# An adaLN decoder layer on eight cores: order of the first norm's sums, inversions, weight splits and scales

**Trace summary.** How to read it: one execution, slowest core, us unless ns; L and a number is a source line. 1 busy time by engine, 2 the same in 40 slices (tenths; PEclk the granted TensorE clock), 3 DMA queues, 4 the chain that set the end, 5 groups by cost and what they waited for, 6 DMA issues and landing times.

```text
span 944.3 us, 10688 instructions; the slowest of 8 cores (938.8 to 944.3 us)
## 1 busy us (share of the span) xinstructions
PE 898.9 (95%) x3946; PEld 718.2 (76%) x3946; DVE 695.8 (74%) x969; ACT 377.6 (40%) x613; POOL 157.2 (17%) x111
## 2 busy tenths in 40 slices
PE   6589999999999999999999999999998999989995
PEld 2368888888888888888888887888887874658884
DVE  3798867858677586786767877678568877379976
ACT  5334116142341432414234142241445445378874
POOL 0000741121311212112121121212216200000000
PEclk9699999999999999999999999999999999999999
DMA  8784111352340422503325034241123529239992
GB/s 255 231 281 144 35 67 51 84 179 71 107 157 23 162 85 96 172 22 117 129 90 176 25 111 134 90 142 37 45 91 111 179 99 306 87 126 314 338 323 101
DMA packets 35943, 127.31 MB, mean 135 GB/s; under 512 B 4098, under 2 KB 5298, under 8 KB 35380
## 3 DMA queue, kind: packets, MB, share of 16 engines
q1 hardware_dynamic: 35748, 126.11, 40.9%
q0 software_dynamic: 144, 0.52, 0.1%
HBM read 126.09 MB, written 2.11 MB: 136 GB/s over the span
## 4 chain that ended last, share of the span: by engine, by line
PE 79%; DVE 11%; DMA 4%; issue 2%; ACT 2%; SPq 1%; POOL 0%; DVEq 0%; POOLq 0%; ACTq 0%
PE ps L780 21%; PE ps L781 21%; PE ps L782 21%; PE ps L1223 6%; PE ps L1240 3%; DMA w_raw<-wstream_in 2%; DVE mod_raw L1790 1%; PE ps L1160 1%; DVE op_lo L1843 1%; DMA x<-xT_in 1%; PE ps L970 1%; PE ps L1088 1%; DVE tt L1880 1%; DVE w_lo L2230 1%; DVE h_lo L1887 1%
## 5 line engine op out<-in xcount | busy, mean ns | idle before, releaser
L1958 DVE SCALAR_TENSOR_TENSOR x<-ps,gate_v,x 128x512 f32<-128x512 f32 x176 | 129.2, 747 | 44.5 <-PE ps L782 44.0
L1340 ACT ACTIVATE op_hi<-s_sums 128x512 fp32r<-128x512 f32 x72 | 44.5, 628 | 206.0 <-PE ps L782 84.9
L780 PE MATMUL ps<-u_lo,op_hi 128*128 128x512 f32 x288 | 112.4, 390 | 0.5 <-DVE u_lo L2016 0.5
L780 PE MATMUL ps<-h_lo,op_hi 128*128 128x512 f32 x288 | 112.2, 390 | 0.2 <-DVE op_lo L1843 0.2
L781 PE MATMUL ps<-u_hi,op_lo 128*128 128x512 f32 x288 | 112.1, 389 | 0.0
L782 PE MATMUL ps<-u_hi,op_hi 128*128 128x512 f32 x288 | 112.1, 389 | 0.0
L782 PE MATMUL ps<-h_hi,op_hi 128*128 128x512 f32 x288 | 112.1, 389 | 0.0
L781 PE MATMUL ps<-h_hi,op_lo 128*128 128x512 f32 x288 | 112.0, 389 | 0.0
L1843 DVE TENSOR_TENSOR op_lo<-s_sums,op_hi 128x512 fp32r<-128x512 f32 x72 | 59.6, 838 | 47.5 <-ACT op_hi L1340 47.3
L1843 DVE TENSOR_TENSOR op_lo<-w_raw,op_hi 128x512 fp32r<-128x512 f32 x90 | 72.8, 809 | 19.0 <-ACT op_hi L1340 17.9
L780 PE MATMUL ps<-t_lo,op_hi 128*128 128x512 f32 x216 | 84.0, 389 | 0.0
(11 more groups left out here) (257 smaller groups left out, 1799.2 us busy)
## 6 DMA issues: line engine op xcount, KB each, us to landing
w_raw<-wstream_in SPq DMA_DIRECT2D x91, 512.0 KB, 5.3
raw_h<-wstream_in SPq DMA_DIRECT2D x51, 512.0 KB, 14.0
late_raw<-w_modT_in SPq DMA_DIRECT2D x48, 512.0 KB, 3.4
mod_raw<-w_modT_in SPq DMA_DIRECT2D x24, 512.0 KB, 7.7
x<-xT_in SPq DMA_DIRECT2D x8, 512.0 KB, 9.5
wo_hi<-wo_in SPq DMA_DIRECT2D x1, 3072.0 KB, 13.4
line_dram<-line_row SPq DMA_DIRECT2D x1, 1536.0 KB, 13.5
w_uq<-uq_in SPq DMA_DIRECT2D x1, 1024.0 KB, 7.3
```

Source lines behind the costliest of these rows:

```text
L780: pe.matmul(psum, wh, al, start=start, stop=False, **group)
L1340: act.activation(op_hi[:, m % RING, :], op_source(i, m), ACT.Copy).then_inc(hi_split, 1)
L1958: dve.scalar_tensor_tensor(out=x[:, d, half(h)], in0=ps[:, down_bank(i, n), :], scalar=gate_v[:, 0, d:d + 1], in1=x[:, d, half(h)], op0=AL ...
```

**Old kernel.**

| | us |
|---|---|
| time, median of 3 (range) | 946.56 (945.86 to 947.49) |
| the profiled execution's own time | 946.1 |
| its span, slowest core (all cores) | 944.3 (938.8 to 944.3) |
| TensorE matmuls busy | 898.9 (95%) |
| VectorE busy | 695.8 (74%) |
| ScalarE busy | 377.6 (40%) |
| HBM read | 126.09 MB |

**Computes.**

```python
def rms_norm(x, g):
    y = xf * lax.rsqrt(jnp.mean(xf * xf, axis=-1, keepdims=True) + EPS)
    return y * g
def modulate(h, shift, scale):
    return h * (1 + scale) + shift
def swiglu(h, w_gate, w_up, w_down):
    return (jax.nn.silu(h @ w_gate) * (h @ w_up)) @ w_down

mod = jax.nn.silu(c) @ w_mod + b_mod              # 9 vectors of 1024: shift, scale, gate, three times
h = modulate(rms_norm(x, norm_ffn1), sh1, sc1)
x = x + 0.5 * g1 * swiglu(h, ffn1_gate, ffn1_up, ffn1_down)     # D 1024, D_FF 2816
h = modulate(rms_norm(x, norm_mix), sh2, sc2)
x = x + g2 * token_mixing(h, ...)                 # sliding-window GQA and latent attention
h = modulate(rms_norm(x, norm_ffn2), sh3, sc3)
x = x + 0.5 * g3 * swiglu(h, ffn2_gate, ffn2_up, ffn2_down)
out = rms_norm(x, norm_final)                     # x: (1, 1024, 1024) f32
```

**Patch.** VectorE adds the squares of both halves before it inverts either; both square roots are taken after the last square, and both inversions follow the first column of the modulation. The first weight tile's high part is made right behind the square roots, and its low part at the head of the norm; the second weight tile is split between the scaling of the two halves of chunk 0 and their low parts. `first_scale` goes from VectorE to ScalarE: it takes the sum times the gain plus a bias that VectorE has made once, (b + 1) times gain. The load of ScalarE's Silu table goes from ahead of the copies of `r_sb` to behind chunk 2. In chunk 0 the two scaled tiles stand together, then the two low parts. The hunks left out declare semaphores and let the second and third norm share three semaphores.

```diff
@@ -319,6 +319,8 @@
         square_added = sem("square_added")
         first_totaled = sem("first_totaled")
         r_copied = sem("r_copied")
+        scale_bias_ready = sem("scale_bias_ready")
+        first_scaled = sem("first_scaled")
         sum_used = sem("sum_used")
         raw_landed = [sem(f"raw_landed{j}") for j in range(RAW)]
         hi_split = sem("hi_split")
@@ -1362,6 +1361,13 @@
                 act.activation(h_hi[:, c, half(h)], tt[:, n % 2, :], ACT.Identity,
                                bias=mod[:, 3 * KC * s + 2 * c:3 * KC * s + 2 * c + 1]).then_inc(n_hi, 1)
 
+            def first_scale(c):
+
+                act.wait_ge(scale_bias_ready, 1)
+                act.wait_ge(mod_summed, 2 * c + 2)
+                act.activation(scale_v[:, 0, c:c + 1], mod_sum[:, 2 * c + 1:2 * c + 2], ACT.Identity,
+                               bias=scale_bias[:, c:c + 1], scale=gain(0)[:, c:c + 1]).then_inc(first_scaled, 1)
+
             def first_shift(c):
                 act.wait_ge(mod_summed, 2 * c + 1)
                 act.activation(mod[:, 2 * c:2 * c + 1], mod_sum[:, 2 * c:2 * c + 1], ACT.Identity,
@@ -1415,22 +1421,24 @@
                 for c in range(KC):
                     first_square(0, c)
                 for c in range(KC):
-                    if c == KC - 2:
-                        deviation(0, D, (first_totaled, 1))
                     first_square(1, c)
-                deviation(1, D, (first_totaled, 2))
-                load_table(ACT.Silu, 3)
+                for h in range(NH2):
+                    deviation(h, D, (first_totaled, h + 1))
+                hi_part(0, None)
                 for h in range(NH2):
                     act.wait_ge(r_ready, h + 1)
                     act.activation(r_sb[:, h, :], ps[:, r_bank(h), :], ACT.Copy).then_inc(r_copied, 1)
                 for c in range(KC):
+                    first_scale(c)
                     first_shift(c)
+                    if c == 0:
+                        hi_part(1, None)
                     for h in range(NH2):
                         shifted(0, h, c)
-                        if c == 0:
-                            hi_part(h, None)
                     if c in (1, 2):
                         hi_part(c + 1, None)
+                    if c == 2:
+                        load_table(ACT.Silu, 3)
 
             def first_step():
                 for f in range(FPI):
@@ -1803,14 +1811,6 @@
             def shift(s, c):
                 n = 3 * KC * s + 2 * c
                 return mod[:, n:n + 1]
-
-            def first_scale(c):
-
-                n = 2 * c + 1
-                dve.wait_ge(mod_summed, n + 1)
-                step(dve.scalar_tensor_tensor(out=scale_v[:, 0, c:c + 1], in0=mod_sum[:, n:n + 1],
-                                              scalar=scale_bias[:, c:c + 1], in1=gain(0)[:, c:c + 1],
-                                              op0=ALU.add, op1=ALU.mult))
 
             def first_gate():
@@ -1901,18 +1901,22 @@
 
             def first_norm():
 
+                lo_part(0)
                 for c in range(KC):
-                    first_scale(c)
+                    dve.wait_ge(first_scaled, c + 1)
                     for h in range(NH2):
                         scaled_tile(0, h, c)
-                        if c == 0:
-                            lo_part(h)
-                        else:
+                        if c > 0:
                             early_modulation()
-                        shifted_lo(0, h, c)
+                        elif h == 1:
+                            lo_part(1)
+                        if c > 0:
+                            shifted_lo(0, h, c)
                     if c in (1, 2):
                         lo_part(c + 1)
                     if c == 0:
+                        for h in range(NH2):
+                            shifted_lo(0, h, c)
                         early_modulation()
                         early_modulation()
@@ -2315,13 +2319,13 @@
             dve.tensor_tensor(line[:], ps[0:SWA_HEADS, 7, 0:LINE], line[:], ALU.add).then_inc(line_added, 1)
             dve.wait_ge(const_landed, 16)
             dve.wait_ge(small_landed, 16)
-            step(dve.tensor_scalar(scale_bias[:], bmod[:, 0:GATE_AT].rearrange("p (c t) -> p c t", t=2)[:, :, 1],
-                                   1.0, None, ALU.add))
-            invert(0)
+            dve.scalar_tensor_tensor(out=scale_bias[:], in0=bmod[:, 0:GATE_AT].rearrange("p (c t) -> p c t", t=2)[:, :, 1],
+                                     scalar=1.0, in1=gain(0), op0=ALU.add, op1=ALU.mult).then_inc(scale_bias_ready, 1)
             add_squares(1)
-            invert(1)
             dve.wait_ge(c_ready, 1)
             early_modulation()
+            for h in range(NH2):
+                invert(h)
             early_modulation()
             first_norm()
             first_step()
```

More of the change, by code:

```diff
@@ L420, in build @@
         x2_done = sem("x2_done")
-        x2_squared = sem("x2_squared")
-        x2_summed = sem("x2_summed")
-        x2_std_done = sem("x2_std_done")
+        own_squared = sem("own_squared")
+        own_summed = sem("own_summed")
+        own_std_done = sem("own_std_done")
         xn_done = sem("xn_done")
@@ L440, in build @@
         x3_done = sem("x3_done")
-        x3_squared = sem("x3_squared")
-        x3_summed = sem("x3_summed")
-        x3_std_done = sem("x3_std_done")
         out_ready = sem("out_ready")
@@ L1684, in hi2_part, with squares @@
                 act.activation(w_hi[:, n % SPLIT, :], raw2(n), ACT.Copy).then_inc(hi2_split, 1)
-            def squares(source, scratch, j, ready, signal):
+            def squares(source, scratch, j, ready):
                 for h in range(NH2):
@@ L1690, in squares, with token_deviation @@
                     act.activation(scratch[:, half(h)], source[:, half(h)], ACT.Square,
-                                   accum_out=own_ss[:, j, h:h + 1]).then_inc(signal, 1)
-            def token_deviation(j, ready, signal):
-                act.wait_ge(ready, 1)
+                                   accum_out=own_ss[:, j, h:h + 1]).then_inc(own_squared, 1)
+            def token_deviation(j):
+                act.wait_ge(own_summed, j)
                 act.activation(own_std[:, j:j + 1], own_ss[:, j, 0:1], ACT.Sqrt, bias=eps[:, 0:1],
-                               scale=1.0 / D).then_inc(signal, 1)
+                               scale=1.0 / D).then_inc(own_std_done, 1)
             def own_norm():
-                squares(x2, squares2, 1, x2_done, x2_squared)
-                token_deviation(1, x2_summed, x2_std_done)
+                squares(x2, squares2, 1, x2_done)
+                token_deviation(1)
                 copy_gate(gate3_b, 0, 1, gate3_done)
@@ L1768, in _ @@
             second_ffn()
-            squares(x3, squares2, 2, x3_done, x3_squared)
-            token_deviation(2, x3_summed, x3_std_done)
+            squares(x3, squares2, 2, x3_done)
+            token_deviation(2)
         @block.vector
@@ L2238, in residual, with token_sums, token_inverse @@
                     dve.tensor_tensor(to[:, half(h)], to[:, half(h)], source[:, half(h)], ALU.add).then_inc(done, 1)
-            def token_sums(j, ready, signal):
-                dve.wait_ge(ready, 2)
+            def token_sums(j):
+                dve.wait_ge(own_squared, NH2 * j)
                 dve.tensor_tensor(own_ss[:, j, 0:1], own_ss[:, j, 0:1], own_ss[:, j, 1:2], ALU.add
-                                  ).then_inc(signal, 1)
-            def token_inverse(j, ready):
-                dve.wait_ge(ready, 1)
+                                  ).then_inc(own_summed, 1)
+            def token_inverse(j):
+                dve.wait_ge(own_std_done, j)
                 step(dve.reciprocal(own_rstd[:, j:j + 1], own_std[:, j:j + 1]))
@@ L2252, in own_norm @@
                 residual(x2, gate2_b, x_tok, mixed, x2_done)
-                token_sums(1, x2_squared, x2_summed)
-                token_inverse(1, x2_std_done)
+                token_sums(1)
+                token_inverse(1)
                 dve.wait_ge(gate_spread, 2)
@@ L2302, in output @@
                 residual(x3, gate3_b, x2, y2_ready, x3_done)
-                token_sums(2, x3_squared, x3_summed)
-                token_inverse(2, x3_std_done)
+                token_sums(2)
+                token_inverse(2)
                 dve.wait_ge(gfin_landed, 16)
```

**Outcome.** Change in run time: -0.76%.

| | before | after |
|---|---|---|
| ratio of the times, 95% interval | 1 | 0.9924 (0.9912 to 0.9936) |
| that ratio in us of 946.5 | | 7.2 less (6.1 to 8.3) |
| median of 6 runs, us | 947.02 | 940.48 |
| the same without the runs over 1.5% above the fastest (1 and 2), us | 946.56 | 940.07 |
| span of core 5, us | 944.3 | 936.4 |

The medians of the last row lie 6.5 us apart, inside the interval of the ratio.

The account below looks back on a forecast made before the run. VectorE's chain bounds the start to about 62 us, then TensorE: 7.5 us at chunk 1, plus about 0.25 in each of two chunks, less some 0.6 for the table, leaves 7.4; less 0.6 for clock: 939.8 us, range 937.6 to 943.0.

Parts of the forecast that it names:

- That each us at the start is a us at the end: Start up to about 62 us: what VectorE's chain gains before TensorE runs without a gap moves the end by as much.
- The sums: Both halves' squares added as they land: last sum done at 22.9 us, 4.1 earlier; spread's copy ends at 29.3, not 33.2.
- Chunk 0: Low part moved into the spread's wait, halves not taking turns: chunk 1's first tile at about 36.5, not 44.04, 7.5 us earlier.
- The scales on ScalarE: Scales made on ScalarE give about 0.25 us in each of two more chunks after chunk 1's first tile.
- The Silu table: Table load, now between chunks 2 and 3 on ScalarE, takes some 0.6 us back.
- The clock: Where TensorE becomes the bound: 0.6 us taken off, since TensorE may do more work at the half level.
- The loads: Weight and modulation tiles come early enough, as their loads hang on the first low part, itself 8 us earlier.
- The way to the other side: TensorE, fed sooner, keeps 1.2 GHz some 16 us longer, loses about 8 us: 947.5 us; no separate chance given.

**Why the prediction was right.**

It gave 6.8 us less, from a gain of 7.4 us at the point where TensorE becomes the bound, less 0.6 for the clock. Measured were 7.2 us less in time (ratio 0.9924, interval 0.9912 to 0.9936), and 7.0 us at that point in the trace (61.83 to 54.82 us), which is 7.5 when both kernels are counted from their last squares.

The mechanism was right. That the size came so close is in part luck: the scales on ScalarE were forecast to give 0.5 us in all and cost 0.6, the clock was forecast to cost 0.6 us and cost next to nothing, and the new order of chunk 0 gave 0.3 us more than was put down for it.

**The main cause.** VectorE's serial chain sets the start of this kernel, up to the point where TensorE runs without a gap, and two idle stretches were taken out of it. One: VectorE no longer waits for the first half's inversion before it adds the second half's squares. In the kernel before it idled 4.07 us for the square root ahead of that inversion, and 1.79 and 1.73 us for ScalarE's two high parts in chunk 0:

```profile
20.72 0.18 DVE L1861 RECIPROCAL rstd<-std 128x4 f32<-128x4 f32 x1 [4.07 <-ACT std L1356]
...
39.57 1.22 DVE L1838 TENSOR_TENSOR ring_lo<-w_raw,ring_hi 128x1024 fp32r<-128x1024 f32 x1 [1.73 <-ACT ring_hi L1325]
```

With the new order of sums and inversions alone in the kernel before, the kernel took 0.9963 of the time (0.9948 to 0.9978), 3.5 us less, and the first Silu came 3.7 us sooner behind the last square. Two: the rest of the change, which by the trace is the first weight split in the wait for the spread and the new order of chunk 0, in which the two engines no longer take turns (these two were not tried apart; the scales and the Silu table, also in it, cost time). With only the sums and inversions put back as they were, the first Silu still came 3.8 us sooner than before. The two add up to the whole, 7.2 us at the first Silu, within 0.3 us.

**That each us at the start is a us at the end** held. The chain of waits stays 22.1 us on TensorE between the hand-over and the first Silu in both kernels, and the sums alone gave 3.7 us at the first Silu and 3.5 (2.1 to 4.9) in the time.

**The sums** were put at 4.1 us for the last sum and 3.9 for the copy of the spread. Counted from the last squares, the second total came 3.9 us sooner (6.1 against 2.2 us behind the start of the last pair) and the copy 3.7 us, and 3.7 us is what this part was worth at the first Silu when it was made alone. The traces show the dependence itself. In the old order the cores differed by 1.4 us in the time from their last square to their first Silu, but only by 0.05 us (63.20 to 63.25) in the time from their first inversion: all that follows hung on that inversion. With the new order alone they differed by 0.1 us counted from the last square (by 0.7 in an execution on another chip).

**Chunk 0** was put at 3.6 us more (7.5 at the first tile of chunk 1). That tile moved from 44.04 to 36.88 us, 7.6 us when counted from the last squares; 3.9 of them lie between the copy of the spread and this tile.

**The scales on ScalarE** were expected to give 0.25 us in each of two chunks. This step was wrong in sign. A scale on VectorE takes 0.30 us between the end of the modulation's column and the first tile of chunk 1; on ScalarE it takes 0.51 us. Most of the difference is the operation itself, 0.22 us on VectorE and 0.39 on ScalarE; going over and coming back adds 0.05 us. The rows of core 5, before (the tile follows at 44.04) and after (the tile follows at 36.88):

```profile
43.66 0.08 DVE L1790 DVE_READ_ACCUMULATOR2_ANT mod_sum<- 128x1 f32 x1
43.78 0.22 DVE L1811 SCALAR_TENSOR_TENSOR scale_v<-mod_sum,scale_bias,small 128x1 f32<-128x1 f32 x1
```

```profile
36.29 0.08 DVE L1798 DVE_READ_ACCUMULATOR2_ANT mod_sum<- 128x1 f32 x1
...
36.46 0.39 ACT L1368 ACTIVATE scale_v<-mod_sum,scale_bias,small 128x1 f32<-128x1 f32 x1 [3.79 <-DVE mod_sum L1798]
```

Only behind a weight split, in chunk 2, does it hide and save 0.25 us: there the forecast figure was right. In the kernel after, VectorE idles for such factors three times before TensorE is the bound (the waits of core 5, 30 to 60 us: engine, line <- releaser: us in total, times, longest):

```profile
DVE tt L1880 <- ACT scale_v L1368: 2.3, 3, 1.2
```

With the scales made by VectorE again and all else as after, the first Silu came 0.6 us sooner (53.86 us behind the last square, against 54.48). Of the longest of the three waits, 1.23 us in chunk 0, only about 0.3 us is a loss: the second weight split stands behind ScalarE's high part anyway.

**The Silu table** was put at 0.6 us of loss between chunks 2 and 3. That was right: VectorE idles 0.57 us there, and with the load moved behind chunk 5 the first Silu came 0.5 us sooner in the mean of the cores (53.94 us behind the last square, against 54.48). The timeline of the kernel after shows how the table and the scale stand in line:

```profile
47.92 1.28 ACT L1725 ACT_TABLE_LOAD   x1
49.22 0.20 ACT L1725 ACTIVATE table_scratch<-eps 128x1 f32<-128x1 f32 x1
49.33 0.37 ACT L1368 ACTIVATE scale_v<-mod_sum,scale_bias,small 128x1 f32<-128x1 f32 x1
49.60 0.28 ACT L1373 ACTIVATE mod<-mod_sum,small 128x1 f32<-128x1 f32 x1
```

The Trainium skill's page "ScalarE: Activation LUTs", section "What ACT_TABLE_LOAD costs", gives about 1283 ns for the load, which this trace shows too (1.28 us), and about 1380 ns of draining with it, 2.66 us for a switch. Here the next activation starts 1.30 us after the load does, and the scale 1.41 us after: no run of this case shows the second part. At chunk 3 the cost of the table and that of the scale are one and the same wait. The first tile of chunk 3 starts 27.26 us behind the last square in the kernel after (most cores), 26.56 with the scales on VectorE and 26.62 with the table moved, so the 0.6 and 0.5 us must not be added. What both together would bring was not tried.

**The clock.** 0.6 us were taken off for more work at the lower of TensorE's two levels (1.2 and 2.4 GHz). The trace shows the reverse: between 46 and 56 us the mean grant of core 5 rose from 0.79 to 1.00, and seven of the eight cores had 1.00 there, where in the kernel before one had it and the others 0.67 to 0.83. In both kernels core 5's matmuls fell to the low level behind a wait, of 2.64 us at 40.85 before and of 2.99 us at 39.50 after. They were back at the full level at about 50 us before, with another wait of 1.59 us at 46.65 in between, and at about 42.7 us after, with no such wait in between. Nor was the low clock of before a cost that the change paid back: there TensorE still waited for VectorE's low parts, 1.70 us at 53.00, 0.83 at 55.47 and 0.60 at 61.83, so its slower matmuls ended within those waits:

```profile
53.00 0.50 PE L780 MATMUL ps<-h_lo,ring_hi 128*128 128x512 f32 x1 [1.70 <-DVE h_lo L1887]
...
55.47 0.50 PE L780 MATMUL ps<-h_lo,ring_hi 128*128 128x512 f32 x1 [0.83 <-DVE h_lo L1887]
```

The eight cores of the kernel before agree: their mean grants between 37 and 56 us lay between 0.64 and 0.82, and yet the time from their first inversion to their first Silu was the same within 0.05 us. So a higher grant had nothing to give there, and the clock is no part of the gain. This is read from traces; no run held the clock fixed. In a faster kernel the clock begins to matter: in the kernel after, the one core with a mean grant of 0.73 took 52.56 us from its first inversion to its first Silu, where the three with 1.00 took 52.38 to 52.42. With the table behind chunk 5, the one core at 0.73 took 52.50 us, where the others, at 0.91 and more, took 51.61 to 51.76.

**The loads** were said to come early enough. With them held as late as in the kernel before, six cores of eight kept the full gain, and two waited 1.65 and 0.48 us for a tile of `w_mod` and lost 1.7 and about 0.4 us of it. So the gain is not theirs, but the new order needs them: with the loads left where they were, the slack is about nothing, and the slowest of the eight cores, which is what the metric counts, kept 5.5 of the 7.2 us in that trace.

The way to the other side was a TensorE that keeps the low level some 16 us longer and loses 8 us by it. It did not come: on core 5 the low level lasted about 3 us in the kernel after and about 9 us in the kernel before. Core 0 of the kernel after had matmuls of 0.63 us from 40.9 to 49.8 us, and lost only about 0.15 us by it.

**What to carry to other kernels.**

Find the point from which the bound engine runs without a gap, and count only what is gained before it: there the gain came out at the end (3.7 us at the first Silu, 3.5 in the time), and behind it a longer wait of VectorE cost nothing. Look in the start for an engine that waits for a small result of another before work whose data is already there, and for two engines that take turns on halves; a change that is mostly reordering took 7.2 us here. Don't move a one-column operation to another engine to relieve the busy one unless it hides behind other work: here the step took 0.51 us on the idle engine instead of 0.30 on the busy one.

**What the runs showed of the hardware.**

A one-column activation with two operands read per partition (scale and bias) takes 0.37 to 0.39 us, with one (bias) 0.28 us. The Trainium skill's page "ScalarE: Activation LUTs", section "What ACT_TABLE_LOAD costs", states about 93 ns for each such operand; the trace agrees, with 0.10 us between the two. The same column takes VectorE's scalar_tensor_tensor 0.21 us.

TensorE's grant differs from core to core in the same kernel and stretch: in the kernel after the mean between 37 and 56 us lay between 0.73 and 1.00 on the eight cores, while the time from the last square to the first Silu differed by 0.6 us in all.
